# Block attention with moving probabilities, a turn in mid-unit and a halved subtraction, in a fused three-layer kernel

### Which function is being tuned?

```python
s_own = (jnp.einsum('bhqd,bhnd->bhqn', q_c, k_own).astype(jnp.float32) * scale
         + table[:, rel_bucket(d_own)])
s_own = jnp.where(d_own >= 0, s_own, NEG_INF)
...
p = jax.nn.softmax(logits, axis=-1).astype(v.dtype)
...
merged = (jax.nn.sigmoid(z_a) * (y_a @ w_br_attn[l])
...
# third layer, 8 heads
cq, ckv, kpe, z = jnp.split(u, [Q_LORA, Q_LORA + KV_LORA, Q_LORA + KV_LORA + QK_ROPE], axis=-1)
q = (rms_norm(cq, q_norm_g) @ w_uq).reshape(B, S, C_HEADS, QK_HEAD)
kv = (rms_norm(ckv, kv_norm_g) @ w_ukv).reshape(B, S, C_HEADS, QK_NOPE + V_HEAD)
...
o = block_causal_attention(q, k, v).reshape(B, S, C_WIDTH) * jax.nn.silu(z)
return x + o @ w_out
```

### What was edited?

In block attention VectorE divides the probabilities by their row sums (head_divide, behind the split of the piece) before TensorE transposes them. Two heads are weighed together (weigh_pair): the values are stationary, the transposed probabilities move, one head writes PSUM partitions 0 to 63 and the other 64 to 127, so the output is already by channels. ScalarE and VectorE make its high and low parts, pair by pair, and the turn of ya is gone. In the MLA tail the turn of heads 4 to 7 is issued in the middle of a unit of products instead of ahead of it. At one piece (PARTED) VectorE's subtraction is made in two halves, and the step that writes the low part of ckv (boundary) stands between them. The core of the diff:

```diff
+PARTED = p0("cu") + 3
...
-            for n, s in (("ya", 26), ("yr", 28), ("ym", 32)):
+            for n, s in (("yr", 28), ("ym", 32)):
...
                 n = SMAX.index(j)
-                pe.wait_ge(s_jx, n + 1)
+                if JOBS[j][0] == "moba":
+                    pe.wait_ge(s_jr, j + 1)
+                else:
+                    pe.wait_ge(s_jx, n + 1)
...
+            def weigh_pair(h):
+
+                j = job("moba", h)
+                if h > 1:
+                    pe.wait_ge(s_yalo, h // 2)
+                pe.wait_ge(s_jpe, j + 1)
+                if h == 1:
+                    chunk_free(pe, c0("qkv") + 2)
+                for k, keys, queries in ((0, slice(0, S), slice(0, S)), (1, slice(S, TRI), slice(P, S))):
+                    for n in (0, 1):
+                        i = mm(A[3][n * 64:n * 64 + 64, queries], tok[:, 2, k, (h - 1 + n) * 64:(h + n) * 64],
+                               prob_t[:, n, keys], start=k == 0, stop=k == 1)
+                i.then_inc(s_yo, 1)
+
             def head_weigh(p):
                 if head_at(p - 3) is None:
                     return
                 kind, h = head_at(p - 3)
+                if kind == "moba":
+                    if h % 2:
+                        weigh_pair(h)
+                    return
                 j = job(kind, h)
-                if j >= 1:
-                    pe.wait_ge(s_jn, j)
+                if j == MOBA_H:
+                    pe.wait_ge(s_yalo, 4)
+                else:
+                    pe.wait_ge(s_jn, j - MOBA_H)
...
-            def z_unit(e):
+            def z_unit(e, mid=None):
...
                 for j in range(4):
+                    if j == 2 and mid:
+                        mid()
                     kb = 4 * (i_ % 2) + j
...
-            def out_unit(e):
+            def out_unit(e, mid=None):
...
                 for h in range(2):
+                    if h and mid:
+                        mid()
                     for j in range(2):
...
-                    if e < MLA_H:
+                    if e < 4:
                         mla_turn(e)
                     for k in ((0, 1), (2,), (3,))[e] if e < 3 else ():
                         mla_pe_turn(k)
+                    mid = (lambda: mla_turn(e)) if 4 <= e < MLA_H else None
                     if e < 6:
-                        z_unit(e)
+                        z_unit(e, mid)
                     else:
-                        out_unit(e)
+                        out_unit(e, mid)
 
...
-                        pe.wait_ge(s_tlo, sum(fills(("ya", "yr", "ym")[i_ // 2])[:2]))
+                        if i_ == 0:
+                            pe.wait_ge(s_yalo, 4)
+                        else:
+                            pe.wait_ge(s_tlo, sum(fills(("yr", "ym")[i_ // 2 - 1])[:2]))
...
+                if head_at(p - 3) and head_at(p - 3)[0] == "moba" and head_at(p - 3)[1] % 2:
+                    h = head_at(p - 3)[1]
+                    act.wait_ge(s_yo, h // 2 + 1)
+                    act.wait_ge(s_mm, p0("qkv"))
+                    nc.scalar.copy(x1hi[:, h // 2, :], A[3][:, 0:S]).then_inc(s_yahi, 1)
...
+            def split_part(p, h):
+
+                dve.wait_ge(s_hi, p + 1)
+                c = slice(h * D, h * D + D)
+                return V.tensor_tensor(wlo[:, p % RING, c], raw[:, p % RING, c],
+                                       whi[:, p % RING, c].bitcast(F32), ALU.subtract)
...
-                        s_, w = (0, 64) if kind == "moba" else (7, P)
+                        s_, w = 7, P
                         for t in range(T):
                             i = V.tensor_scalar(tok[:, s_, t, h * w:h * w + w], A[3][:, t * P:t * P + w],
                                                 rsum[:, t:t + 1], None, ALU.mult)
...
+                if head_at(p - 3) and head_at(p - 3)[0] == "moba" and head_at(p - 3)[1] % 2:
+                    h = head_at(p - 3)[1]
+                    dve.wait_ge(s_yahi, h // 2 + 1)
+                    V.tensor_tensor(x1lo[:, h // 2, :], A[3][:, 0:S], x1hi[:, h // 2, :].bitcast(F32),
+                                    ALU.subtract).then_inc(s_yalo, 1)
+
+            def head_divide(p):
+
+                if head_at(p - 1) is None or head_at(p - 1)[0] != "moba":
+                    return
+                j = job(*head_at(p - 1))
+                dve.wait_ge(s_jx, j + 1)
+                order(V.reciprocal(rsum[:, :], psumr[:, j % 4, :]))
+                for t, (a, b) in enumerate(((0, P), (P, TRI))):
+                    i = V.tensor_scalar(prob[:, j % 2, a:b], prob[:, j % 2, a:b], rsum[:, t:t + 1], None, ALU.mult)
+                i.then_inc(s_jr, 1)
...
+                if p == PARTED:
+                    split_part(p + 2, 0)
+                    boundary(p)
+                    split_part(p + 2, 1).then_inc(s_lo, 1)
+                elif p not in LATE_SPLIT and p > 0:
                     split(p + 2)
+                head_divide(p)
...
-                boundary(p)
+                if p != PARTED:
+                    boundary(p)
```

More of the change, by code:

```diff
@@ L81, in c0 @@
     return FIRST[name][1]
-TURNS = [("ya", 4), ("yr", 4), ("ym", 4), ("merged", 8), ("ffn", 8),
+TURNS = [("yr", 4), ("ym", 4), ("merged", 8), ("ffn", 8),
          ("ml", 8), ("mla", 8), ("ckv", 2), ("cq", 3)]
@@ L302, in program @@
             "probs_turned", "probs_turned_copied", "head_weighed", "head_done"))
+        s_yo, s_yahi, s_yalo, s_jr = (sem(n) for n in (
+            "moba_pair_weighed", "moba_y_hi", "moba_y_lo", "moba_probs_divided"))
         s_rot, s_ident, s_half = sem("rotated"), sem("ident_loaded"), sem("halves_ready")
@@ L365, in fills @@
             return base, (kb + 1) // 2, kb
-        DEST = {"ya": (x1hi, x1lo, 0),
-                "yr": (x1hi, x1lo, 4), "ym": (x0hi, x0lo, 4), "merged": (x0hi, x0lo, 0),
+        DEST = {"yr": (x1hi, x1lo, 4), "ym": (x0hi, x0lo, 4), "merged": (x0hi, x0lo, 0),
                 "ffn": (x1hi, x1lo, 0), "ml": (x0hi, x0lo, 0), "mla": (x0hi, x0lo, 0),
@@ L382, in turn_bank @@
         def turn_bank(name, i):
-            return A[0] if name in ("ya", "yr", "ym") else A[i]
+            return A[0] if name in ("yr", "ym") else A[i]
         def turn_source(name, t, kb):
@@ L392, in turn_source @@
                 return cu[:, t, a:a + P]
-            if name in ("ya", "yr", "ym"):
-                return tok[:, {"ya": 0, "yr": 3, "ym": 7}[name], t, c]
+            if name in ("yr", "ym"):
+                return tok[:, {"yr": 3, "ym": 7}[name], t, c]
             return tok[:, 10 + kb // 4, t, (kb % 4) * P:(kb % 4) * P + P]
@@ L535, in turn @@
                             pe.wait_ge(s_hg, 2 * (i // 2) + t + 1)
-                    if name == "ya":
-                        pe.wait_ge(s_jn, job("moba", MOBA_H - 1) + 1)
+                    if name == "yr":
                         pe.wait_ge(s_jte, len(TURNED))
-                    if name == "yr":
-                        pe.wait_ge(s_jn, job("ret", RET_H - 1) + 1)
+                        pe.wait_ge(s_jn, RET_H)
                     if name == "ym":
-                        pe.wait_ge(s_jn, job("mem", MEM_H - 1) + 1)
+                        pe.wait_ge(s_jn, RET_H + MEM_H)
                     if name == "merged":
@@ L549, in turn @@
                     if base + i >= 1:
-                        pe.wait_ge(s_tlo, base + i if name in ("ya", "yr", "ym") else base)
+                        pe.wait_ge(s_tlo, base + i if name in ("yr", "ym") else base)
                     if name == "mla":
@@ L752, in head_weigh @@
                     buf = prob_t[:, SMAX.index(j) % 2, :]
-                    vs, w = (2, 64) if kind == "moba" else (9, P)
-                    if j == 0:
-                        chunk_free(pe, c0("qkv") + 2)
+                    vs, w = 9, P
                 for i, (t, k, col) in enumerate(src):
@@ L1261, in boundary @@
                     turn_hi("ckv", (0,))
-            FREE = {"ya": p0("qkv"), "yr": p0("qkv"), "ym": p0("br"), "merged": p0("br"),
+            FREE = {"yr": p0("qkv"), "ym": p0("br"), "merged": p0("br"),
                     "ffn": p0("wout"), "ml": p0("up"), "mla": p0("cu") - 2, "ckv": p0("cu"), "cq": p0("cu")}
@@ L1503, in empty @@
                         if name == "z" and n == 4:
-                            act.wait_ge(s_jo, MOBA_H)
+                            act.wait_ge(s_yo, MOBA_H // 2)
                         for t in range(T):
@@ L1926, in head_dve @@
             def head_dve(p):
-                if head_at(p - 3):
+                if head_at(p - 3) and head_at(p - 3)[0] != "moba":
                     kind, h = head_at(p - 3)
                     j = job(kind, h)
-                    dve.wait_ge(s_jo, j + 1)
+                    dve.wait_ge(s_jo, j - MOBA_H + 1)
                     if kind == "ret":
@@ L2277, in _ @@
                     ml_dve(p)
-                if p not in LATE_SPLIT and p > 0:
+                if p == PARTED:
[3 more added lines that the diff above has]
```

(2 more changed lines are left out.)

### Where does the old version spend its time?

How to read it: one execution, slowest core, us unless ns; L and a number is a source line. 1 busy time by engine, 2 the same in 40 slices (tenths; PEclk the granted TensorE clock), 3 DMA queues, 4 the chain that set the end, 5 groups by cost and what they waited for, 6 DMA issues and landing times.

```text
span 793.4 us, 11940 instructions
## 1 busy us (share of the span) xinstructions
PE 777.7 (98%) x4616; PEld 686.7 (87%) x4616; DVE 562.7 (71%) x911; ACT 434.6 (55%) x594; POOL 132.3 (17%) x103
## 2 busy tenths in 40 slices
PE   9999999999999999999999999999999999999998
PEld 7788888888888899999988888999799878978886
DVE  5655666885468687787874385689965896887785
ACT  6754544345443575556644374555756335889650
POOL 0002920000000005444441000023005000016000
PEclk9999999999999999999999999999999999999999
DMA  9986434334454565555545536435474415644311
GB/s 340 408 289 248 166 134 159 127 141 158 164 198 169 192 238 199 187 186 174 199 161 210 183 136 212 159 117 189 164 261 161 159 59 207 232 143 157 107 54 54
DMA packets 23364, 142.78 MB, mean 180 GB/s; under 512 B 3564, under 2 KB 4472, under 8 KB 7312
## 3 DMA queue, kind: packets, MB, share of 16 engines
q1 hardware_dynamic: 20160, 134.51, 47.5%
q10 hardware_dynamic: 1776, 4.12, 1.4%
q0 software_dynamic: 1376, 3.43, 1.2%
HBM read 140.97 MB, written 2.64 MB: 181 GB/s over the span
## 4 chain that ended last, share of the span: by engine, by line
PE 82%; DVE 10%; ACT 3%; DMA 2%; issue 2%; SPq 0%; ACTq 0%; DVEq 0%
PE gemm L493 17%; PE gemm L495 16%; PE gemm L494 16%; PE gemm L499 8%; PE gemm L501 8%; PE gemm L500 8%; DVE wlo L1682 3%; DMA raw<-in_weights 2%; ACT whi L1171 2%; DVE xc L2210 1%; PE head L757 1%; PE head L559 1%; PE head L682 1%; PE head L733 1%; DVE xmlo L1837 1%
## 5 line engine op out<-in xcount | busy, mean ns | idle before, releaser
L1682 DVE TENSOR_TENSOR wlo<-raw,whi 128x2048 fp32r<-128x2048 f32 x121 | 280.4, 2318 | 106.0 <-ACT whi L1171 105.8
L1171 ACT CAST whi<-raw 128x2048 fp32r<-128x2048 f32 x121 | 230.7, 1907 | 192.6 <-PE gemm L495 112.9
L493 PE MATMUL gemm<-whi,x0hi 128*128 128x512 f32 (+2 forms) x400 | 157.1, 393 | 1.4 <-DVE wlo L1682 1.4
L495 PE MATMUL gemm<-whi,x0lo 128*128 128x512 f32 (+2 forms) x400 | 153.9, 385 | 0.0
L494 PE MATMUL gemm<-wlo,x0hi 128*128 128x512 f32 (+2 forms) x400 | 153.6, 384 | 0.0
L499 PE MATMUL gemm<-x1hi,whi 128*128 128x256 f32 x400 | 113.6, 284 | 0.0
L501 PE MATMUL gemm<-x1hi,wlo 128*128 128x256 f32 x400 | 113.2, 283 | 0.0
L500 PE MATMUL gemm<-x1lo,whi 128*128 128x256 f32 x400 | 113.2, 283 | 0.0
L493 PEld LDWEIGHTS gemm<-whi,x0hi 128*128 128x128 f32 x400 | 75.1, 188 | 17.6 <-DVE wlo L1682 2.3
L495 PEld LDWEIGHTS gemm<-whi,x0lo 128*128 128x128 f32 x400 | 75.0, 188 | 14.8
L494 PEld LDWEIGHTS gemm<-wlo,x0hi 128*128 128x128 f32 x400 | 75.3, 188 | 13.4
(11 more groups left out here) (362 smaller groups left out, 1330.7 us busy)
## 6 DMA issues: line engine op xcount, KB each, us to landing
raw<-in_weights SPq DMA_DIRECT2D x122, 1024.0 KB, 4.7
raw<-in_weights SPq DMA_DIRECT2D x4, 512.0 KB, 6.1
bias_rows<-bias_row POOLq DMA_DIRECT2D x1, 1536.0 KB, 19.8
memt<-in_memt SPq DMA_DIRECT2D x4, 256.0 KB, 5.1
tok<-in_mem SPq DMA_DIRECT2D x1, 1024.0 KB, 7.0
xt<-in_xt SPq DMA_DIRECT2D x2, 512.0 KB, 11.4
xres<-in_x ACTq DMA_DIRECT2D x1, 1024.0 KB, 8.9
bias<-bias_rows POOLq DMA_DIRECT2D x8, 128.0 KB, 5.0
```

What stands on the lines that cost most here:

```text
L493: mm(o, xh, wh, start=start, stop=False)
L495: return mm(o, xl, wh, start=False, stop=stop)
L1171: nc.scalar.copy(whi[:, p % RING, :], raw[:, p % RING, :]).then_inc(s_hi, 1)
L1682: V.tensor_tensor(wlo[:, p % RING, :], raw[:, p % RING, :], whi[:, p % RING, :].bitcast(F32), ALU.subtract).then_inc(s_lo, 1)
```

### How fast was the old version?

| | |
|---|---|
| time, median of 3 runs | 795.5 us (795.1 to 795.79) |
| the profiled execution's own time | 795.22 us |
| its span | 793.4 us |
| TensorE busy | 777.7 us (98%) |
| VectorE busy | 562.7 us (71%) |
| ScalarE busy | 434.6 us (55%) |
| granted TensorE clock | 1.00 of full speed |

### Faster or slower?

New time over old: 0.9969, so close to no change.

The changed kernel takes 792.99 us (median of 22 runs, 792.4 to 796.8) against 795.52 us (median of 22), a ratio of 0.9969 with a 95% interval of 0.9963 to 0.9975: 2.5 us faster. The profiled execution has a span of 790.9 us, beside 793.4 us before.

A forecast was written before the change was run, and what follows sets the result against it. The prediction took TensorE, busy for 98% of the span, to bound the kernel. From 795.5 us it took 2.4 for block attention, added 2.0 of waits and took 2.2 for late stages: about 792.9, predicted 793.0 us, range 790.6 to 795.8.

The forecast's parts named there:

- TensorE bounds the kernel: Whole kernel: TensorE is busy 98% of the span, so changes to its own sequence and every new wait count in full.
- The new weighing and the missing turn gain 2.4 us: Block attention: four paired weighings save about 1.4 us, and eight output transposes with their breaks about 1 us.
- A pair of heads was sized at 0.86 us: Block attention: weighing a pair, 1.22 us before, was expected to resemble the score pair's 0.86 us if column halves overlap.
- The division costs about 2 us of waits: Block attention: TensorE's transposes wait about 0.5 us for VectorE's division in pieces not opening with a pair; 2 us in all.
- the push of about 1 us: Block attention: in three of four exposed pieces, a pair's hi/lo step first delays VectorE's split by about 1 us.
- The late stages gain 2.2 us: Late stages: shorter waits for cqlo and olo, less four more breaks, gain about 2.2 us.
- The halved subtraction was put at 1.0 us: Late stages: TensorE's 1.3 us wait for cqlo, behind a whole 2.3 us subtraction, falls to about 0.3 us.
- The turn in mid-unit was put at 1.5 us of waits less 0.4 us: MLA tail: half a unit of products covers the 1.5 us olo wait in three units, against 0.4 us for four breaks.
- The rival that was named for the other side: Block attention: column halves run serially, division exposed over 1 us in four pieces; about 796.5 us; slower overall given 0.12.

### Why the prediction came out, and which of its terms did not

The changed kernel is 2.5 us faster, 795.52 to 792.99 us, and the main cause is the two moves in the late stages. The turn in mid-unit alone gave 1.98 us (793.56 us) and the halved subtraction alone 1.05 us (794.49 us); the rewritten block attention alone gave nothing (795.88 us). The three single effects add up to -2.7 us against the measured -2.5 us.

**TensorE bounds the kernel, so its own sequence and its waits count in full.** Borne out: TensorE is busy 98% of the span before and after, and waits taken away came back as time of the whole kernel: with the halved subtraction alone the wait on cqlo, the low part of ckv, fell from 1.31 to 0.24 us in the trace and the kernel gained 1.05 us.

**The new weighing and the missing turn gain 2.4 us.** With the division left out the new block attention took 793.88 us, 1.7 us less than the kernel before, and by TensorE's boundaries the gain is 2.1 us: 1.11 us in the head stages and 0.99 us for the turn. (From the first turn to the last, the trace is 2.0 us shorter, 134.51 against 136.51 us; in the rest of these two executions, where nothing is changed, 0.4 us goes the other way.) The step was a little large. A pair of heads was sized at 0.86 us from the score pair; it lengthens a boundary by 0.95 us (0.91 us with the transposes and the turn alone, 1.86 us with a pair weighed ahead of them). The two column halves do overlap, as assumed: their records start in pairs. The Trainium skill, TensorEngine Tiling (Array Packing), section Key Properties, says that "Tiles operate independently"; the trace agrees, with two records starting at 90.92 us, and it held with the issue order of the halves changed.

**The division costs about 2 us of waits, so block attention comes out near even.** Borne out in size: with the division 795.88 us, without it 793.88 us. What makes the wait is the place of the division: it stood behind VectorE's 2.3 us subtraction of the weights, with TensorE's transposes due as it ended. With the division ahead of the subtraction the kernel took 793.67 us, 2.2 us less, though VectorE did the same work and even waited for the exponentials. How the wait was to come about was only half right. About 0.5 us was forecast at each of the four boundaries that open with the transposes, which makes 2 us only if the push of about 1 us that the high and low parts of a pair give the subtraction costs nothing more. That push is there (VectorE stood 1.33 us for ScalarE's high part before 94.77 us), but the four boundaries lost 0.70, 0.92, 0.13 and 0.13 us. In the same place behind the subtraction, the two multiplies took 0.83 and 1.32 us at the first two and 0.55 us at the others. In the profile of the block attention alone, 0.74 us was lost one boundary earlier instead of at the first of these, after VectorE had waited 2.17 us for the transfer of the bias table. Neither the long multiplies nor the transfer was in the forecast, so the 2 us came out in part by luck. The spread fits: with the division behind the subtraction the block attention alone ran from 795.4 to 798.0 us, with it ahead from 793.5 to 794.3 us and without it from 793.5 to 794.2 us.

**The late stages gain 2.2 us.** This is the term that was mis-sized: the two moves gave 3.0 us. The halved subtraction was put at 1.0 us and gave 1.05 us. The turn in mid-unit was put at 1.5 us of waits less 0.4 us for four more breaks, 1.1 us (the two terms add up to 2.1 us, and 2.2 us was written), and gave 1.98 us. The list of waits understates such a wait. TensorE's timelines show it, first of the kernel before:

```profile
745.26 0.59 PE L892 MATMUL head<-pe_q 128*128 128x256 f32 x2
746.76 0.41 PE L865 MATMUL head<-ident,qn_c 128*128 128x128 f32 x2 [0.91 <-DVE olo L2190]
747.01 0.38 PE L865 MATMUL head<-ident,kn_c 128*128 128x128 f32 x2
747.14 0.47 PE L493 MATMUL gemm<-whi,x0hi 128*128 128x512 f32 x1
```

then of the changed kernel:

```profile
744.68 0.59 PE L913 MATMUL head<-pe_q 128*128 128x256 f32 x2
744.93 0.58 PE L495 MATMUL gemm<-whi,x0hi 128*128 128x512 f32 x1
...
746.27 0.39 PE L497 MATMUL gemm<-whi,x0lo 128*128 128x512 f32 x1
746.50 0.38 PE L886 MATMUL head<-ident,qn_c 128*128 128x128 f32 x2
746.72 0.38 PE L886 MATMUL head<-ident,kn_c 128*128 128x128 f32 x2
746.86 0.48 PE L495 MATMUL gemm<-whi,x0hi 128*128 128x512 f32 x1
```

The row says 0.91 us, but it counts from the modelled end of the product before. The boundary as a whole took 4.20 us, where the one at the next head, without a wait, took 3.11 us: the wait cost 1.09 us. The three such boundaries, 4.20, 3.65 and 3.56 us, held 2.08 us in all. And a break in mid-unit costs 0.05 us, not 0.1: after the change the two parts take 2.57 and 0.59 us, 3.16 us together against 3.11. That is 2.08 - 0.2, about 1.9 us. In the changed kernel olo is ready at 746.02, before the turn at 746.50: half a unit of products covers the wait, as forecast. VectorE's row there:

```profile
745.61 0.41 DVE L2247 SCALAR_TENSOR_TENSOR olo<-head,ohi 128x256 fp32r<-128x256 f32 x1
```

So the total came out at 792.99 us, beside a forecast of 793.0 us, because two sizes erred against each other: the late gain was 0.8 us larger than forecast, and the block attention, by its median, 0.3 us slower where a gain of 0.4 us was forecast, which is 0.7 us short. That they cancel is luck. The rival that was named for the other side, column halves one after the other and over 1 us of exposed division in each of four pieces, did not come about: the halves overlap, and no boundary of the changed kernel's profile lost more than 0.92 us. The changed kernel with the division ahead of the subtraction was not run, so whether its 2.2 us would come on top stays open.

### What carries over to other kernels?

On an engine that is busy nearly all the time, look first at its few listed waits, and ask what independent work it has at hand to put in front of each: moving a small step half a unit later gave 2 us for 0.05 us a break. Size such a wait by the length of the whole boundary with and without it, not by the row of the wait alone. When a rewrite moves work to another engine, look for where that engine's order puts it: a division placed behind a 2.3 us operation gave back all that the cheaper products had saved, and let whatever delayed that engine (a late transfer, a slow multiply) through to the busy one.

### What did the runs show of the hardware?

VectorE's two multiplies of the division (128 x 128 and 128 x 256) took 0.55 us for five of the eight heads in the changed kernel's trace, 0.83 us for one and 1.32 us for two. The long ones coincide with work of GpSimd; its timeline after:

```profile
95.34 2.67 POOL L2426 TENSOR_TENSOR tok<-tok 128x256 f32<-128x256 f32 x1
97.97 0.72 POOL L2427 TENSOR_TENSOR tok<-tok 128x256 f32<-128x256 f32 x1
```

against VectorE's 97.53 to 98.85 us, while at 112.50, where GpSimd had long finished, it is:

```profile
112.50 0.55 DVE L2022 TENSOR_SCALAR prob<-prob,rsum 128x128 f32<-128x128 f32 x2
```

GpSimd's own operation takes 0.74 us otherwise and 2.67 us beside VectorE's subtraction. The Trainium skill, SBUF — State Buffer, section SBUF: two separate sides, calls the port pair that the two share "an exclusive lock, not a bandwidth split"; the trace agrees in that the multiplies beside GpSimd's work are longer by 0.77 us and GpSimd's operation beside the subtraction by 1.93 us, but no run here took GpSimd's work away, so the cause is argued and not shown.

A product of 64 moving columns costs nearly what one of 128 costs: three of them took 0.61 us (111.58 to 112.19), and three with 128 columns 0.67 us (140.68 to 141.35) in the kernel before.
